# Light blocks behind the keys in two parts, with dense chunks between the parts

**Profile.** The page is one execution under the profiler, slowest core; times in us unless marked ns, Lnnn a source line. Parts: engine busy times, 40 slices in busy tenths (PEclk is TensorE's granted clock), DMA queues, the critical chain, the costliest instruction groups (busy, mean ns, idle before and its releaser), DMA issues.

```text
span 1225.8 us, 13436 instructions; the slowest of 8 cores (1219.3 to 1225.8 us)
## 1 busy us (share of the span) xinstructions
PE 908.0 (74%) x5522; PEld 460.8 (38%) x5522; DVE 456.1 (37%) x827; ACT 273.8 (22%) x359; POOL 72.4 (6%) x81
## 2 busy tenths in 40 slices
PE   5678878789887888988888888666656665765555
PEld 3233334445656556665656556210010211110010
DVE  4233232453232555645555545220001135633332
ACT  3211121431112342433454523100000041000001
POOL 0000000000000000000000000000000024432310
PEclk8889989889888888998889989765565785655655
DMA  9999999999999999999999999999999999999997
GB/s 302 341 336 334 345 334 339 344 344 307 341 339 329 334 338 336 334 338 326 330 335 322 345 341 327 341 337 343 338 340 344 334 319 332 339 341 335 339 338 242
DMA packets 56532, 407.81 MB, mean 333 GB/s; under 512 B 6284, under 2 KB 6680, under 8 KB 6936
## 3 DMA queue, kind: packets, MB, share of 16 engines
q1 hardware_dynamic: 46824, 339.38, 82.0%
q0 software_dynamic: 9216, 67.11, 16.2%
q10 hardware_dynamic: 432, 0.46, 0.1%
HBM read 406.67 MB, written 0.26 MB: 332 GB/s over the span
## 4 chain that ended last, share of the span: by engine, by line
DMA 52%; PE 35%; DVE 5%; ACT 4%; issue 3%; POOL 0%; DVEq 0%; POOLq 0%; ACTq 0%
PE heavy_sum L651 19%; DMA ring<-w_x 15%; DMA ring<-peer_up,expert_u 11%; PE front L651 11%; DMA ring<-w_brc 6%; DMA ring<-w_out 5%; PE side L651 4%; DMA ring<-w_brb 3%; DMA ring<-w_cm 3%; ACT w_hi L1026 3%; DMA ring<-w_c 2%; DMA ring<-w_hid 2%; DMA ring<-w_query 1%; PE front L740 1%; DMA ring<-w_k 1%
## 5 line engine op out<-in xcount | busy, mean ns | idle before, releaser
L651 PE MATMUL heavy_sum<-n_parts,w_hi 128*128 128x512 f32 x704 | 200.6, 445 | 66.6 <-ACT w_hi L1026 66.6
L651 PE MATMUL front<-ring,n_own 128*32 128x512 f32 (+1 forms) x1216 | 187.9, 626 | 46.1 <-DMA ring<-w_b 12.1
L651 PEld LDWEIGHTS heavy_sum<-n_parts,w_hi 128*128 128x128 f32 x704 | 149.9, 219 | 108.0 <-issue 74.7
L1192 DVE TENSOR_TENSOR w_lo<-ring,w_hi 128x2048 fp32r<-128x2048 f32 x40 | 91.7, 2293 | 118.4 <-ACT w_hi L1026 117.3
L987 ACT ACTIVATE parts<-front 128x512 f32<-128x512 f32 x78 | 45.8, 589 | 356.9 <-PE front L651 356.9
L651 PEld LDWEIGHTS front<-ring,n_own 128*32 128x32 f32 (+1 forms) x1216 | 46.6, 119 | 159.0 <-issue 88.1
L651 PE MATMUL front<-ring,z_and_y 128*32 128x512 f32 (+1 forms) x384 | 65.3, 758 | 43.8 <-DMA ring<-w_brc 38.1
L1026 ACT ACTIVATE w_hi<-ring 128x2048 fp32r<-128x2048 f32 x40 | 76.2, 1905 | 64.4 <-DMA ring<-w_x 64.2
L651 PEld LDWEIGHTS heavy_sum<-n_parts,w_lo 128*128 128x128 f32 x640 | 82.0, 191 | 3.2
L651 PE MATMUL heavy_sum<-n_parts,w_lo 128*128 128x256 f32 x640 | 82.9, 282 | 0.0
L1222 DVE TENSOR_REDUCE taps<-front 128x128 f32<-128x512 f32 x16 | 11.1, 691 | 167.6 <-PE front L740 167.2
(11 more groups left out here) (258 smaller groups left out, 821.5 us busy)
## 6 DMA issues: line engine op xcount, KB each, us to landing
ring<-w_x SPq DMA_DIRECT2D x40, 1024.0 KB, 17.6
ring<-w_z SPq DMA_DIRECT2D x32, 1024.0 KB, 12.6
ring<-w_brc SPq DMA_DIRECT2D x32, 1024.0 KB, 19.8
ring<-w_q SPq DMA_DIRECT2D x16, 1024.0 KB, 16.2
ring<-w_k SPq DMA_DIRECT2D x16, 1024.0 KB, 19.0
ring<-w_c SPq DMA_DIRECT2D x16, 1024.0 KB, 19.3
ring<-w_hid SPq DMA_DIRECT2D x16, 1024.0 KB, 19.2
ring<-w_b SPq DMA_DIRECT2D x16, 1024.0 KB, 16.8
```

The source lines that it names most:

```text
L651: return nc.tensor.matmul(o, l, r, start=start, stop=stop, skip_group_check=True)
L1192: v.tensor_tensor(rest, whole, w_hi[d % 2][:, :].bitcast(F32), ALU.subtract).then_inc(lo_done, 1)
```

**Old kernel.**

| | before |
|---|---|
| median of 3 runs | 1223.2 us (1221.77 to 1228.07) |
| profiled execution, its own time | 1227.6 us |
| span of its slowest core (core 6) | 1225.8 us |
| spans of the cores | 1219.3 to 1225.8 us |
| TensorE busy | 908.0 us (74%) |
| VectorE busy | 456.1 us (37%) |
| ScalarE busy | 273.8 us (22%) |
| bytes read from HBM | 406.67 MB, 332 GB/s over the span |
| chain that ended last, by engine | DMA 52%, TensorE 35%, VectorE 5%, ScalarE 4% |

**Reference program.**

```python
n = rmsnorm(h)
u = n @ w_in                       # q, k, v; b, c, hid of a short convolution; z, x, B, C, dt of an SSD; three gates
y_a = short_conv_mixer(u_a, conv_a_w) @ w_branch_a
y_b = stick_breaking_attention(u_b) @ w_branch_b
y_c = mamba2_ssd(u_c, ...) @ w_branch_c      # causal convolution and SiLU of x, B, C, then the scan
h = h + (g_a * y_a + g_b * y_b + g_c * y_c) @ w_out
h = h + peer_ffn(rmsnorm(h))       # retrieval of single-neuron experts
return rmsnorm(h)
```

**Modification.** A light block with more than one chunk now stands in the list as two items, `light` with its first half of the chunks and `rest` with the others. After each half at most one dense chunk is placed, and never behind another one. The copy of the bank and the turn come after the second half. The PSUM bank is kept from the first half to the copy. The key blocks, of one chunk, and the blocks ahead of them and behind the dense chunks stay whole.

```diff
+    def split_light(kind, g):
+        add_light(kind, g)
+        lights[-1].first = lights[-1].chunks // 2
+        return ("rest", len(lights) - 1)
...
     for kind, g in order:
-        if chunks_in(kind):
-            add_light(kind, g)
-        else:
-            between.setdefault(len(items) - 1, []).append((kind, g))
-        ahead += work_of(kind) - pace * chunks_in(kind)
-        while dense and ahead + (DENSE_WORK - pace) / 2 < 0:
-            items.append(heavy(*dense.pop(0)))
-            ahead += DENSE_WORK - pace
+        halves = 2 if chunks_in(kind) else 1
+        for half in range(halves):
+            if not chunks_in(kind):
+                between.setdefault(len(items) - 1, []).append((kind, g))
+            elif half == 0:
+                rest = split_light(kind, g)
+            else:
+                items.append(rest)
+            ahead += (work_of(kind) - pace * chunks_in(kind)) / halves
+            if dense and items[-1][0] != "heavy" and ahead + (DENSE_WORK - pace) / 2 < 0:
+                items.append(heavy(*dense.pop(0)))
+                ahead += DENSE_WORK - pace
...
-        if side == "light":
-            at(slot + 1, "turn", i)
+        if side != "heavy":
+            if side == "rest" or lights[i].first == lights[i].chunks:
+                at(slot + 1, "turn", i)
             continue
...
-                    for u in range(l.chunks):
-                        wait_chunk(n0 + u)
+                    for v, u in enumerate(parts_of(side, i)):
+                        wait_chunk(n0 + v)
...
-                    act.wait_ge(used, DONE_OF["light", i])
+                    act.wait_ge(used, max(DONE_OF["light", i], DONE_OF.get(("rest", i), 0)))
```

More of the change, by code:

```diff
@@ L127, in __init__ @@
         self.kind, self.part, self.width, self.chunks = kind, part, width, chunks
+        self.first = chunks
 def make_plan():
@@ L275 @@
 _done = 0
-for _side, _i in [e for e in PLAN if e[0] in ("light", "heavy")]:
+for _side, _i in [e for e in PLAN if e[0] in ("light", "rest", "heavy")]:
     CHUNK_OF[_side, _i] = N_CHUNKS
-    for _ in range(LIGHTS[_i].chunks if _side == "light" else 1):
+    for _ in range(1 if _side == "heavy" else LIGHTS[_i].first if _side == "light" else LIGHTS[_i].chunks - LIGHTS[_i].first):
         _done += 1
-        if _side == "light" or HEAVIES[_i][0] != "ka":
+        if _side != "heavy" or HEAVIES[_i][0] != "ka":
             USED_OF.append(_done)
@@ L283, with parts_of, ends @@
     DONE_OF[_side, _i] = _done
+def parts_of(side, i):
+    l = LIGHTS[i]
+    return range(l.first) if side == "light" else range(l.first, l.chunks)
+def ends(side, i):
+    return side == "rest" or LIGHTS[i].first == LIGHTS[i].chunks
 GATHERS = [e for e in PLAN if e[0] in ("expert_down", "expert_up")]
@@ L316 @@
 SPLIT_BEFORE = {}
-_items = [e for e in PLAN if e[0] in ("light", "heavy")]
+_items = [e for e in PLAN if e[0] in ("light", "rest", "heavy")]
 for _n, _e in enumerate(_items):
@@ L583, in _ @@
                             load(CHUNK_OF[event], source)
-                    if event[0] == "light":
+                    if event[0] in ("light", "rest"):
                         l, n = LIGHTS[event[1]], CHUNK_OF[event]
-                        for u in range(l.chunks):
-                            load(n + u, weights[l.kind][l.part, u])
+                        for v, u in enumerate(parts_of(*event)):
+                            load(n + v, weights[l.kind][l.part, u])
                         if l.kind == "brc" and l.part == 3:
@@ L691, in key_light, with value_light @@
                     last.then_inc(used, 1)
-                def value_light(i):
-                    l, n0 = LIGHTS[i], CHUNK_OF["light", i]
+                def value_light(side, i):
+                    l, n0 = LIGHTS[i], CHUNK_OF[side, i]
                     pe.wait_ge(side_read, SIDE_OF["mix", 8 * (l.part // 2) + 7] + 1)
                     pe.wait_ge(parts_done, i - 1)
-                    for u in range(l.chunks):
-                        wait_chunk(n0 + u)
+                    for v, u in enumerate(parts_of(side, i)):
+                        wait_chunk(n0 + v)
                         at = OWN * (4 * (l.part % 2) + u)
@@ L704, in value_light, with light @@
                                       mixed[k // 2][:, T * (k % 2) + at:T * (k % 2) + at + OWN],
-                                      ring[(n0 + u) % RING][:, k * P:(k + 1) * P], k < 4, k >= KD - 4)
+                                      ring[(n0 + v) % RING][:, k * P:(k + 1) * P], k < 4, k >= KD - 4)
                         last.then_inc(used, 1)
-                def light(i):
-                    l, n0 = LIGHTS[i], CHUNK_OF["light", i]
+                def light(side, i):
+                    l, n0 = LIGHTS[i], CHUNK_OF[side, i]
                     if l.kind == "k":
@@ L713, in light @@
                     if l.kind == "v":
-                        value_light(i)
+                        value_light(side, i)
                         return
@@ L728, in light @@
                             last = mm(light_sum[i % 2][at:at + l.width, :], f[:, KPC * u + c, :],
-                                      ring[(n0 + u) % RING][:, c * WIDE:(c + 1) * WIDE],
+                                      ring[(n0 + v) % RING][:, c * WIDE:(c + 1) * WIDE],
                                       u == 0 and c < tiles, u == l.chunks - 1 and c >= KPC - tiles)
@@ L803, in _ @@
                     kind, i = event
-                    if kind == "light":
-                        light(i)
+                    if kind in ("light", "rest"):
+                        light(kind, i)
                     elif kind == "turn":
@@ L1031, in _ @@
                         high(d)
-                    if kind == "light":
+                    if kind in ("light", "rest") and ends(kind, i):
                         light(i)
```

**After the run.** Run time went up by 5.9%.

The changed kernel takes 1297.79 us (median of 4 runs) against 1223.59 us before on the same chip, 74 us more: 1.0594 times as long, 95% interval 1.0555 to 1.0633. Three of the runs took 1296.39 to 1298.01 us; in the fourth, 1322.92 us, the cores of one die showed a lower clock than the others, and such slow runs are left out of every ratio here.

What follows compares the result with a forecast made beforehand. The prediction took the limit to pass from the weight stream (111 chunks x 3.1 = 344 us) to the split chain (31 periods of about 12.4 us, 384 us), costing about 40 us: 1263 us, range 1226 to 1310.

Steps and rivals of the forecast that it cites:

- the stream was the limit before: Late blocks, about 440 to 770 us: weight loading bounds, DMA 100% busy at 338 GB/s, TensorE busy 43 of 50 us.
- smoother releases: Late blocks: steadier freeing for the weight stream could return at most some 5 us.
- the chain: Between dense chunks: half_sum, wait for VectorE's convolution, SiLU, then w_hi; 5.3 to 6.4 us, becoming the limit instead of DMA.
- half a light block too short to fill it: Gap after each dense chunk: a whole light block hides 3.6 us there; half of one cannot fill the gap.
- The period of a dense chunk: Late blocks after the change: chain plus dense chunk, about 12.4 us; 31 take 384 us.
- the late part: Behind the keys: 20 light blocks, about 31 dense chunks; exposed chains rise from about 20 to one per dense chunk.
- The clock: TensorE: a dense chunk takes 6.0 us, or 8.5 with its w_hi part at low clock after idling; mean 6.5.
- The case of 3.45 us: Profile before, TensorE: a w_hi part at the low clock after 3.45 us of idling, making that dense chunk 8.5 us.
- nothing later gives it back: After the late blocks: the cost of about 40 us is not recovered.
- The way out: Late blocks: if the chain fits the stream's 11.1 us per dense chunk (5.3 plus 5.8), smoother releases bring about 1219 us.

**Why the prediction held, and which terms were off.**

The forecast was 1263 us, about 40 us more than before; the measured time is 1297.79 us, 74 us more. Direction and mechanism held; the forecast loss was a little over half of the measured one, and the time lies inside the range, 1226 to 1310 us, because the range is wide.

The main cause: the change drew 13 pairs of dense chunks apart, and ScalarE, which walks the list in order, rounds a dense chunk into w_hi ahead of its neighbour's end only when the two stand side by side. Elsewhere w_hi waits for TensorE's end, half_sum, VectorE's convolution and SiLU. With only the two roundings (w_hi on ScalarE, w_lo on VectorE) issued one dense chunk earlier, in the changed order, the time came back to 0.9976 of before; with the order of before and the pairs' early rounding taken away it rose to 1.0616 (two runs), about as with the change (1.0594).

- **That the stream was the limit before, and that smoother releases could return little.** Right. The DMA was 100% busy before, from 500 to 550 us; with the halves and the early rounding it is so again, and the gain over the kernel before is 0.24% (interval 0.04% to 0.45%), about 3 us.
- **That the chain would take the limit over, with half a light block too short to fill it.** Right. TensorE's wait for w_hi grew from 66.6 to 116.4 us, the DMA share fell from 0.99 to 0.85 over the late blocks, and the half block fills 1.92 us of gaps of 5.3 us and more. The Trainium skill, "TensorE: Matmul & The Clock Gate", in the table at its head, calls the queues of ScalarE and VectorE strictly first in, first out; the trace agrees: in the last 30 dense chunks every w_hi copy stands behind the SiLU issued before it, and none of the 30 waited for its chunk to land.
- **The period of a dense chunk, forecast as 12.4 us.** Too short: the last 30 chunks start 13.40 us apart. This is the mis-sized term: it priced the late part (20 light blocks and about 31 dense chunks behind the keys) at 40 us where 67.6 were lost. The stream's 11.1 us per chunk was well read (11.07 measured before). The dense chunk was put at 6.5 us; its w_hi part alone takes 5.16 us in the mean of these 30 chunks (4.51 before), which with 1.9 us for the w_lo part is 7.1 us. The gap between chunks, put at 5.3 to 6.4 us with 5.9 taken, is the other 6.3 us: on VectorE the folds and decay work of a light block and of the groups stand ahead of the convolution in some gaps.
- **The clock.** The prediction knew of a w_hi part that took 6.42 us after 3.45 us of idling, but gave such parts about the weight that they had before the change. Of the last 30 w_hi parts, 22 ran in 3.9 us before and 9 after; 21 came after more than 3 us of idling, against 8 before. When three added matmuls filled the wait ahead of each of 25 dense chunks, the kernel became 36 us faster, of 67 us that the change costs on that chip. Not all of the 36 us is what the change brought: with the waits filled the w_hi matmuls take 187.1 us, less than the 200.6 us of the kernel before, and the change itself had added 23.6 us to them. So by these figures between a third and about a half of the loss is the lower clock that comes with the waits (23.6 of the 70 us between the profiled spans, 36 of 67 us), and the rest is the waits themselves. The case of 3.45 us that the prediction went by was of another kind, too: there the copy into w_hi had itself waited 1.96 us for its chunk, so the stream, and not the chain alone, made that idling.
- **The part ahead of the late blocks.** It was not priced. 7.8 us were lost there, where two more pairs were drawn apart; how much of it is theirs was not separated.
- **That nothing later gives it back.** Nearly: the last dense chunk starts 75.4 us later, the profiled spans end 70.0 us apart.
- **The way out, that the chain fits into the stream's 11.1 us per chunk.** It did so in few places: of the 29 steps after the change, 5 take 11.07 to 11.1 us, and 22 take 12.6 to 16.2.

Which link of the chain is worth most (SiLU's place, the tables that ScalarE loads between functions, VectorE's order) was not tried, nor was the early w_hi on ScalarE apart from the early w_lo on VectorE.

**What to carry to other kernels.**

When a list of events is reordered, look at what each in-order engine does between two items that used to be neighbours: work that was issued ahead because of the old neighbourhood may now stand behind a whole chain. Separate the two things then: choose the order of the stream, and issue the preparation of the next item by its own distance, ahead of the post-processing of the last. And price a new wait of TensorE twice, by the wait and by the slower matmuls that can follow it.

**What the runs showed of the hardware.**

Added work on TensorE shortened the kernel: 75 float32 matmuls that compute nothing of use, 70.2 us busy by the profile's model and lying in waits, took 36 us off. In the changed kernel's last 30 dense chunks the 16 w_hi matmuls took 5.3 to 6.7 us in 18 of the 21 cases after a wait of more than 3 us; where the wait had been filled down to about half a microsecond they took 3.9 us. The length of the wait does not decide it alone: in the changed kernel a w_hi part after an idle 3.06 us took 3.88 us at 834.68, and one after an idle 1.24 us took 5.48 us at 777.89.
